# Filler matmuls taken out of three RMS norms and from behind an expert loop

**Profile.** The page is one execution under the profiler, slowest core; times in us unless marked ns, Lnnn a source line. Parts: engine busy times, 40 slices in busy tenths (PEclk is TensorE's granted clock), DMA queues, the critical chain, the costliest instruction groups (busy, mean ns, idle before and its releaser), DMA issues. The chain is left out here.

```text
span 2208.3 us, 38183 instructions
## 1 busy us (share of the span) xinstructions
PE 2048.2 (93%) x16548; PEld 1437.5 (65%) x16549; DVE 690.7 (31%) x1260; ACT 463.2 (21%) x930; POOL 0.2 (0%) x4
## 2 busy tenths in 40 slices
PE   7999999999988989999988889987998999799998
PEld 4787878877876664455623236632566886588887
DVE  2684324326632020121122121121214654621112
ACT  1333000023332111121122211121213215620001
POOL 0000000000000000000000000000000000000000
PEclk8999999999998999999999999999999999999999
DMA  9664576736336978879989999989994491033450
GB/s 374 223 229 153 203 290 231 269 122 222 118 131 255 380 288 286 300 269 372 358 353 405 410 405 377 378 326 405 387 390 151 153 312 51 16 118 134 153 172 20
DMA packets 222190, 562.24 MB, mean 255 GB/s; under 512 B 12856, under 2 KB 112072, under 8 KB 212296
## 3 DMA queue, kind: packets, MB, share of 16 engines
q1 hardware_dynamic: 217184, 552.35, 68.1%
q10 hardware_dynamic: 4840, 7.35, 1.0%
HBM read 558.60 MB, written 1.06 MB: 253 GB/s over the span
## 5 line engine op out<-in xcount | busy, mean ns | idle before, releaser
L1734 PE MATMUL ps<-ring,experts_xg 128*32 128x256 f32 (+1 forms) x6144 | 303.3, 353 | 24.6 <-issue 15.2
L1348 PE MATMUL ps<-hT,ring 128*128 128x256 f32 x1408 | 315.1, 383 | 9.7 <-DMA ring<-in_ffn_w 9.1
L1348 PEld LDWEIGHTS ps<-hT,ring 128*128 128x128 f32 x1408 | 268.6, 192 | 53.4 <-DMA ring<-in_ffn_w 12.9
L1734 PEld LDWEIGHTS ps<-ring,experts_xg 128*32 128x32 f32 x6144 | 196.9, 110 | 125.6 <-issue 28.7
L2042 DVE TENSOR_TENSOR experts_h<-experts_h,experts_u 128x1024 f32<-128x1024 f32 (+1 forms) x64 | 67.0, 1088 | 594.5 <-ACT experts_h L1975 594.5
L1726 PE MATMUL ps<-ring,experts_xg 128*64 128x512 f32 (+1 forms) x768 | 157.3, 546 | 34.4 <-DMA ring<-in_moe_w 26.7
L1361 PE MATMUL ps<-ffn_h,ring 128*128 128x256 f32 x704 | 159.0, 379 | 0.0
L1361 PEld LDWEIGHTS ps<-ffn_h,ring 128*128 128x128 f32 x704 | 133.7, 190 | 18.1
L655 PE MATMUL ps<-hT,ring 128*128 128x256 f32 (+1 forms) x704 | 141.0, 387 | 3.2 <-PEq L354 2.9
L1726 PEld LDWEIGHTS ps<-ring,experts_xg 128*64 128x64 f32 x768 | 52.1, 136 | 135.5 <-issue 84.8
L1793 PE MATMUL ps<-ring,experts_hT 128*32 128x256 f32 x2304 | 132.0, 379 | 1.4 <-issue 1.2
(11 more groups left out here) (437 smaller groups left out, 2198.2 us busy)
## 6 DMA issues: line engine op xcount, KB each, us to landing
ring<-in_moe_w SPq DMA_DIRECT2D x336, 1024.0 KB, 7.6
ring<-in_ada_w SPq DMA_DIRECT2D x48, 1024.0 KB, 7.4
ring<-in_w_in SPq DMA_DIRECT2D x33, 1024.0 KB, 7.2
ring<-in_ffn_w SPq DMA_DIRECT2D x33, 1024.0 KB, 10.3
ring<-in_w_ada SPq DMA_DIRECT2D x24, 1024.0 KB, 7.0
ring<-in_w_up SPq DMA_DIRECT2D x22, 1024.0 KB, 5.0
ring<-in_w_out SPq DMA_DIRECT2D x12, 1024.0 KB, 6.9
ring<-in_w_down SPq DMA_DIRECT2D x11, 1024.0 KB, 4.8
```

What stands on the lines that cost most here:

```text
L1348: mm = pe.matmul(up(i, j), w[:, k, (i % CT) * P:(i % CT + 1) * P], K.hT[:, k, :], start=(k == 0), stop=(k == KT - 1))
L1734: mm = pe.matmul(K.ps[32 * j:32 * j + 32, 4 + a // 512, a % 512:a % 512 + cw], xg[:, k, 32 * t:32 * t + 32], w[:, kk, cw * c:cw * (c + 1)] ...
```

**Old kernel.**

| What | Value |
| --- | --- |
| time, median of 3 runs | 2211.09 us (2209.76 to 2217.57) |
| time of the profiled execution | 2210.13 us |
| its span | 2208.3 us |
| TensorE matmul busy | 2048.2 us (93%) |
| VectorE, ScalarE busy | 690.7 us (31%), 463.2 us (21%) |
| mean granted clock | 0.983 |
| filler matmuls in the norms (L477) | 42, of 592 ns, from 213.5 to 1967.6 us |
| filler matmuls behind the experts (L1931) | 24, of 592 ns, from 1695.9 to 1705.8 us |
| first product after the norm at 213 us | starts at 219.98 us |
| waits of the matmuls of L1348 for weights, feed-forward 0 | 9.1 us, 6 times |

**Task.**

```python
def rmsnorm(x, g):
    xf = x.astype(jnp.float32)
    y = xf * lax.rsqrt(jnp.mean(xf * xf, axis=-1, keepdims=True) + EPS)
    return (y * g.astype(jnp.float32)).astype(x.dtype)

def adaln(x, g, shift, scale):
    return rmsnorm(x, g) * (1 + scale[:, None, :]) + shift[:, None, :]

for l in range(DEPTH):                       # DEPTH = 2
    hn = adaln(x, mix_norm_g[l], sh_m, sc_m)
    ...
    x = x + g_m[:, None, :] * y              # y: the mixer's output
    hn = adaln(x, ffn_norm_g[l], sh_f, sc_f)
    if l % 2 == 0:
        f = swiglu(hn, ffn_w1[l // 2], ffn_w3[l // 2], ffn_w2[l // 2])
    else:
        f = moe_swiglu(hn, moe_router[l // 2], moe_w1[l // 2], moe_w3[l // 2], moe_w2[l // 2])
    x = x + g_f[:, None, :] * f
```

**Change tried.** The norm loses its arguments for the filler calls, and the loop that issued them; the calls behind the expert loop go too. Nothing else is changed.

```diff
-    def __init__(self, K, s, sq, rs, bank, idle, gain, shift, busy=0, out=None):
+    def __init__(self, K, s, sq, rs, bank, gain, shift, out=None):
...
         mm.then_inc(s("total"), 1)
-        for _ in range(self.busy):
-            pe.matmul(K.ps[:, self.idle, :], K.a("ident"), K.a("alibi")[:, 0:512], start=True, stop=True)
...
-        norm = Norm(K, s, S.rearrange("p a (k t) -> p (a k) t", t=L), rs[:, 0], 4, 5, K.gain[l][:, 1, :],
-                    K.mod[l][:, 0, 24:32], busy=7 if l == 0 else 0)
+        norm = Norm(K, s, S.rearrange("p a (k t) -> p (a k) t", t=L), rs[:, 0], 4, K.gain[l][:, 1, :],
+                    K.mod[l][:, 0, 24:32])
...
-        norm = Norm(K, s, sb("sq", [P, KT, L]), sb("rs", [P, 2, L]), 4, 5, gain, shift, busy=7 if out is None else 0, out=out)
+        norm = Norm(K, s, sb("sq", [P, KT, L]), sb("rs", [P, 2, L]), 4, gain, shift, out=out)
...
                     mm.then_inc(s("total"), 1)
-                    for _ in range(12):
-                        pe.matmul(K.ps[:, 7, :], K.a("ident"), K.a("alibi")[:, 0:512], start=True, stop=True)
                     nc.br("pe_end", engines=only)
...
-        norm = Norm(K, s, B.hc, y, 6, 7, K.gain[2][:, 1, :], K.mod[2][:, 0, 24:32], busy=7)
+        norm = Norm(K, s, B.hc, y, 6, K.gain[2][:, 1, :], K.mod[2][:, 0, 24:32])
```

More of the change, by code:

```diff
@@ L437 @@
 class Norm:
-    def __init__(self, K, s, sq, rs, bank, idle, gain, shift, busy=0, out=None):
-        self.K, self.s, self.sq, self.rs, self.bank, self.idle = K, s, sq, rs, bank, idle
-        self.gain, self.shift, self.busy, self.out = gain, shift, busy, out
+    def __init__(self, K, s, sq, rs, bank, gain, shift, out=None):
+        self.K, self.s, self.sq, self.rs, self.bank = K, s, sq, rs, bank
+        self.gain, self.shift, self.out = gain, shift, out
     def scalar(self, act):
```

**Estimate beforehand.** TensorE was taken to bound the kernel at all four places. Norms at 6.5 us and narrow products at 3.7 us made 10.2 us; with 0.7 us taken off, the forecast was 2220.6 us, range 2215.5 to 2224.5 us.

**After the run.** Change in run time: +0.69%.

The changed kernel took 2230.11 us (median of 9 runs, 2220.82 to 2235.5). The kernel before, run on the same chips, took 2214.96 us (median of 9, 2209.76 to 2219.56). The ratio is 1.0069, with a 95% interval from 1.0052 to 1.0085: 0.69% slower, some 15 us.

A forecast was written before the change was run, and what follows sets the result against it.

The forecast's parts named there:

- The sum is 10.2 us.: All four places: three norms cost 6.5 us, the narrow products behind the experts 3.7 us, 10.2 us in all.
- The clock falls in the idle stretch of the norms and comes back late: Three norms: 6.3 us idle, clock at half after some 4 us, then 2.3 us lost per norm in the next products.
- barrier gain: At the norms: without the fillers, which ended after VectorE's last piece of hT, the barrier comes some 0.13 us earlier each.
- The narrow products: Behind the experts: some 10.7 us idle, then the first 32 take 6.8 us instead of 3.6; 3.7 us lost in all.
- Feed-forward 0 may absorb a part: Feed-forward 0 waits 9.1 us for weights later, which may absorb part of its 2.2 us loss; 0.7 us taken off.
- Elsewhere TensorE hardly waits for weights: Outside feed-forward 0, TensorE hardly waits for weights; no further absorption was taken off.

The follow-up runs named there:

- experiment 2: The changed kernel, with the code of the twelve calls behind the experts kept in place behind a never-taken branch; 2224.2 us, ratio 1.0038 to the kernel before.

**Why the prediction was wrong.**

The prediction took the change for one of clock only, gave the sum of 10.2 us, less 0.7, and forecast 2220.6 us, within 0.5%, with a range of 2215.5 to 2224.5 us. The kernel became 0.69% slower (interval 0.52 to 0.85%) and took 2230.11 us.

- **The main cause, in two halves: idle TensorE lost its clock, and the code that was left moved.** With all fillers executed and only the code of the twelve calls moved behind the loop, the kernel was 0.34% slower (0.16 to 0.52%). With no filler executed and their code kept in its place, it was 0.38% slower (0.19 to 0.56%). Together that is 0.72%, beside 0.69% for the change. The prediction had the second half (9.5 us, beside 8.4 measured, with an interval of 4.2 to 12.4) and not the first. The split holds for these places of the code: with code for 24 calls that never run, and no filler executed, the kernel was 0.87% slower.
- **The step that failed: "The sum is 10.2 us."** It counted what the removed instructions did when they ran, put their place in the code at nothing, and gave no reason for it. The twelve calls behind the experts were 48 instructions that stood ahead of the experts' code, inside the expert loop. Ahead of the last products of an expert with 32-wide products the kernel aligns its code, and at that line the traces have the jump into the next stretch of 256 instructions. Without the 48 the four jumps took 20.2 us in sum instead of 9.0, and the experts' stretch 1040.9 us instead of 1030.7. The 10.2 us are not the jumps alone: TensorE's waits at the experts' products grew by 5.3 us (9.7 more at the down projection behind the jump, 4.4 less at the projections ahead of it), and in that stretch the granted clock was 0.50 for 20.5 us instead of 3.4. With the 48 instructions put back behind a branch that isn't taken, the jumps took 7.4 us and the stretch 1032.1.
- **What the jump waits for.** In the traces of all eight kernels each such jump, 32 in all, ends 2.4 to 2.6 us after the start of a fetch of 16 KB of code. This fetch began between 0.6 us ahead of the jump and 0.2 us behind its start in the kernel before, and 1.3 to 3.7 us behind it after the change. Counted from the fetch ahead of that one, TensorE came to the jump 2.5 to 3.6 us later instead of 4.6 to 5.2, and in three of the four experts the next fetch began later too (5.9 to 6.3 us instead of 4.2 to 5.4). Why it began later isn't shown. The fetch itself took 0.9 to 1.2 us. So the length of a jump, 1.8 to 6.1 us in these two traces, follows the start of the fetch; that the one waits for the other is read from this constant distance, and no run shows it more directly.
- **The clock falls in the idle stretch of the norms and comes back late: right.** The granted clock was 0.50 at the start of all three phases, until 2.8 to 5.7 us behind their first product. It fell 2.2, 5.0 and 4.8 us after TensorE's last product, where the prediction had some 4 us for each. The norms' loss was forecast as 2.3 us each; in the changed kernel it was 1.4, 2.8 and 2.7 us, 6.9 in sum beside 6.9 forecast, and the barrier gain 0.12 beside 0.13 us. The loss varied between traces: the same 64 products behind the first norm lost 1.4 us in the changed kernel and 3.0 in experiment 2's, which has the same norm.
- **The narrow products: right.** The forecast was 3.7 us for the 16-column products behind the experts; their stretch grew from 9.9 to 13.7 us, by 3.8. In the total of a kernel in which only the calls behind the experts didn't run, with their code in place, the loss wasn't resolved (0.05%, from -0.15 to 0.24%).
- **"Feed-forward 0 may absorb a part": likely, not shown in time.** Its waits for weights were 8.7 to 9.8 us in the three kernels whose norm fillers ran and 7.3 to 7.8 in the five without, which points to 1 to 2 us absorbed. Its whole length doesn't show it: 249.9 us before and 246.8 after, but 247.4 to 249.9 with the fillers and 246.7 to 250.1 without.
- **"Elsewhere TensorE hardly waits for weights": wrong, without effect.** In the experts with 64-wide products it waited 48.2 us for weights before, in 75 waits. After the change it was 48.2 us again, so these waits absorbed nothing of the loss.
- **What a single pair of traces adds.** In mixer 1 the changed kernel took 6.1 us more, of which the norm explains 2.8. The rest is a second stretch of half clock at 492 us, where 8-column products run (0.50 from 492.4 to 499.2 us): the products behind them took 5.10 us instead of 2.83. The prediction had no such term. The stretch is missing in the trace of before alone: it is there in full (5.04 us) with all fillers executed and only code moved, and for half as long (4.52 us) with the norms' fillers executed and those behind the experts not. So it comes without the change too. But all five kernels without the norms' fillers have it in full, and whether the fillers made it shorter or rarer stays open. This stretch is a part of why the two spans differ by 23.0 us and the medians by 15.2.
- **The base.** The forecast started from the 2211.09 us of three runs; over more runs the kernel before has 2214.96 us. That is 3.9 of the 9.5 us between forecast and time; the other 5.6 are covered by the placement of code, 7.5 us with an interval of 3.5 to 11.5.

**What to carry to other kernels.**

Work that nobody reads can hold the clock, as it did in the three norms here (1.00 with the fillers, 0.50 without): before taking matmuls out of a wait, look at how long TensorE would then be idle (here 6.18 us, with the fall 2.2 to 5.0 us into it) and at the granted clock behind a like gap, and price the first products of the next phase at half clock (here 1.4 to 2.8 us a norm). Taking instructions out also moves all code behind them up to the next alignment; in a kernel with a loop over large bodies and jumps, count that as a change of its own (here 0.34%, with the jumps at 20.4 us instead of 9.0), and test it by leaving the code in place behind a branch that isn't taken. A long wait put down to "issue", at the same line in turn after turn of a loop, was the sign here: four of up to 4.4 us.

**What the runs showed of the hardware.**

- Code that never runs changed the time: with code for 6, 12 and 24 calls that are never executed, and otherwise the same instructions executed, the ratio to the kernel before was 1.0062, 1.0038 and 1.0087. There is no simple order in it. With 24 the jumps at the end of the experts stayed short (9.2 us in sum) and the waits moved to other products. What decides when a fetch begins wasn't settled.
- A wait at a jump cost twice. Behind the 4.05 us wait at the end of the third expert the 96 products took 6.73 us instead of 5.39, as the granted clock was 0.50 there (1096.6 to 1100.0 us).
- The granted clock also fell with TensorE busy: in mixer 1 of the changed kernel at 492.4 us, while products of 8 columns ran from 489.98 us on without a gap. In the trace of the kernel before the same products ran at full clock (1.00 from 490 to 494 us) and took 3.74 us instead of 4.81.
- All instructions of the same kind in the same place, and still single jumps of 2.5 or 5.9 us in one execution (with code for 6 calls that never run): the last fetch of code ahead of the jump's end began at its start (within 0.1 us) in the short ones, 2.9 and 3.5 us behind it in the long ones.
